# A two-layer latent transformer with expert lookup: part of the second mixer's input projection placed inside the expert steps of the first layer

### What is the reference?

```python
# layer 1 mixer (GLA); h = rmsnorm(x, norm_mix) * (1 + scale) + shift, for latent and context
q, k, v, r, g_f, g_b = jnp.split(h @ w_in, GLA_SPLITS, axis=-1)      # 1024 -> 512, 512, 1024, 1024, 16, 16
log_decay(g, i) = jax.nn.log_sigmoid(g @ gate_w[i] + gate_b[i]) / 16   # per direction i
# chunks of 64 tokens, state S, context first and then the latent, in both directions:
b = jnp.cumsum(gc, axis=3)
k_end = kc * jnp.exp(b_end - b);  decay_end = jnp.exp(b[:, :, :, -1, :])
S = decay_end * S + k_end^T v;    q_dec = qc * jnp.exp(b);  k_inv = kc * jnp.exp(-b)
out = q_dec S + mask(q_dec k_inv^T) v
y = (rmsnorm(out, head_gain) * silu(r)) @ w_out

# expert feed-forward, after each mixer (layer 0: context and latent, layer 1: latent)
act = gelu(h . u[expert]);  out = sum over 128 experts of gate * act * v[expert]
```

### What was edited?

A context or latent tile that is finished early is projected early. Tiles 2 and 3 (context, final after phase 0) and tile 0 (latent, final at step 9 of phase 1) are normalised, modulated and transposed during phase 1, and their products with blocks 1, 2, 3 and 6 of the weights (k, v, gates) run there too, two of eight k slices at a time, between picks 128 and 234 of 256. After phase 1 there remain tile 1 for every block, and tile 0 for blocks 0, 4 and 5. The weight ring brings blocks 1, 2, 3 and 6 during phase 1 and then all seven blocks again. The gate products, the exponentials and logarithms of the gates and the first direction's decay sums are interleaved with the remaining products, and the barrier between the projection and `gla` is gone. Both sets of shift and scale rows now come by the SyncE queue during the expert phases. The context's k and v lie in the third slot of the weight ring, so the query weights of phase 2 are loaded only once the second direction's context updates have read them. The diff, cut to its core; what is left out is the same split of the old helper functions and the new places of q, k, v and r:

```diff
-    stream("gla_in", gla_w_in[0], GLA_IN)
+    stream("gla_pre", gla_w_in[0], GLA_IN, (1, 2, 3, 6))
+    stream("gla_in", gla_w_in[0], GLA_IN, (0, 6, 1, 2, 3, 4, 5))
...
-        mod_loads = key_loads[0] + 16
-        gla_loads = mod_loads + 16 * 3
+        gla_loads = key_loads[0] + 16 * 3
...
+        gla_turns = {34: 2, 50: 3, 146: 0}
+        pre_jobs = {128: (1, 2), 136: (1, 3), 144: (2, 2), 152: (2, 3), 164: (1, 0), 172: (2, 0), 188: (3, 2),
+                    196: (3, 3), 204: (3, 0), 212: (6, 2), 220: (6, 3), 228: (6, 0)}
+        pre_bank = {job: 5 + i % 2 for i, job in enumerate(pre_jobs.values())}
...
+            def gla_pieces(name, n, t, j, ks):
+
+                cols = min(WBLK, GLA_IN - n * WBLK)
+                w = wait_weights(pe, name, n)
+                b = open_bank(pe, (name, n, t), j) if ks[0] == 0 else bank[j]
+                for k in ks:
+                    mm = pe.matmul(b[:, 0:cols], hT0[:, k, t * P:(t + 1) * P], w[:, k, 0:cols],
+                                   start=(k == 0), stop=(k == KC - 1))
+                if ks[-1] == KC - 1:
+                    mm.then_inc(bank_filled[j], 1)
+                    weights_done[name, n] = turn[name, n, t]
+
+            def pre_work(x):
+
+                if x - 9 in gla_turns:
+                    turn_tile("hT1", ffn_in, gla_turns[x - 9], (7, 5))
+                for piece in range(4):
+                    if x - 2 * piece in pre_jobs:
+                        n, t = pre_jobs[x - 2 * piece]
+                        if piece == 0 and n == 1:
+                            for half in range(2):
+                                wait_drained(pe, ("hT1", t, half))
+                        gla_pieces("gla_pre", n, t, pre_bank[n, t], range(2 * piece, 2 * piece + 2))
+
+            def gla_project():
+
+                def job(n, t, j):
+                    gla_pieces("gla_in", n, t, 4 + j, range(KC))
+
+                job(0, 0, 0)
+                turn_tile("hT1", ffn_in, 1)
+                for half in range(2):
+                    wait_drained(pe, ("hT1", 1, half))
+                job(6, 1, 1)
                 pe.wait_ge(pool_loads, gla_loads)
+                for t in (2, 3, 0):
+                    wait_drained(pe, ("gla_pre", 6, t))
+                wait_drained(pe, ("gla_in", 6, 1))
                 for d in range(2):
                     b = open_bank(pe, ("gateT", d), d)
                     for t in range(TILES):
                         mm = pe.transpose(b[0:RANK, t * P:(t + 1) * P], gate_low[:, t, d * RANK:(d + 1) * RANK], ident)
                     mm.then_inc(bank_filled[d], 1)
+                job(0, 1, 0)
                 for d in range(2):
                     wait_drained(pe, ("gateT", d))
-
+                gate_products(0, (0, 1))
+                job(1, 1, 1)
+                gate_products(0, (2, 3))
+                job(2, 1, 0)
+                gate_products(1, (0, 1))
+                job(3, 1, 1)
+                gate_products(1, (2, 3))
+                job(4, 0, 0)
+                decay_sums(0, 0)
+                job(4, 1, 1)
+                decay_sums(0, 1)
+                job(5, 0, 0)
+                decay_sums(0, 2)
+                job(5, 1, 1)
+                decay_sums(0, 3)
+
+            def gate_products(d, tiles):
+
+                for t in tiles:
+                    j = t % 2
+                    b = open_bank(pe, ("z", d, t), j)
+                    pe.matmul(b[:, :], gate_lowT[0:RANK, d, t * P:(t + 1) * P], gate_w[0:RANK, d, :],
+                              start=True, stop=True).then_inc(bank_filled[j], 1)
+
+            def decay_sums(d, t):
+
+                c_incl, c_rest = (C_UPPER, C_LOWER)[d], (C_LOWER_STRICT, C_UPPER_STRICT)[d]
+                pe.wait_ge(decay_ready, count.next("decay"))
+                if t < LAT_TILES:
+                    b = open_bank(pe, ("b", d, t), 2)
+                    pe.matmul(b[:, :], cst[:, c_incl:c_incl + P], log_decay(d, t),
+                              start=True, stop=True).then_inc(bank_filled[2], 1)
+                b = open_bank(pe, ("rest", d, t), 3)
+                pe.matmul(b[:, :], cst[:, c_rest:c_rest + P], log_decay(d, t),
+                          start=True, stop=True).then_inc(bank_filled[3], 1)
+
...
-                turn_rows("hT1", h_gla, range(TILES))
-                project("gla_in", gla_hT, GLA_IN, gla_tiles)
-                if end_stage("pe", pe):
-                    return
+                gla_project()
...
             for n, (name, b, src, cols) in enumerate(blocks):
                 before = slot_before[n]
-                if (name, b) == ("gla_in", 0):
-                    query_read(1, PEER_HEADS - 1)
-                elif before is not None:
+                if (name, b) == ("gla_pre", 2):
+                    query_read(1, PEER_HEADS - 2)
+                elif (name, b) == ("gla_pre", 3):
+                    sp.wait_ge(h_ready, 2 * TILES + LAT_TILES)
+                    shift_and_scale(1, 0, 0)
+                if before is not None:
                     weights_read(*blocks[before][0:2])
...
+                    sp.wait_ge(h_ready, 2 * TILES)
+                    shift_and_scale(1, 0, 1)
...
-                    sp.wait_ge(h_ready, 2 * TILES)
-                    shift_and_scale(1, 0, 0)
                 if (name, b) == ("out1", 1):
+                    j, m = turn["kv", 1, max(i for i, u in enumerate(gla_updates(1)) if u[1] == "ctx")]
+                    sp.wait_ge(bank_filled[j], m + 1)
...
+            def pre_work(x):
+
+                if x in gla_turns:
+                    t = gla_turns[x]
+                    act.wait_ge(y_free, 3 if t == 0 else 2)
+                    squares_of(ffn_in, t)
+                if x - 4 in gla_turns:
+                    roots_of(1, gla_turns[x - 4])
+                if x - 11 in gla_turns:
+                    turn_tile("hT1", hT0, gla_turns[x - 11])
+                if x - 9 in pre_jobs:
+                    gla_copy("gla_pre", *pre_jobs[x - 9])
...
+            def gla_project():
+
+                tile_squares(ffn_in, 1)
+                gla_copy("gla_in", 0, 0)
+                turn_tile("hT1", hT0, 1)
+                gla_copy("gla_in", 6, 1)
                 for d in range(2):
                     b = wait_bank(act, ("gateT", d))
                     act.activation(gate_lowT[0:RANK, d, :], bank[b][0:RANK, :], ACT.Copy).then_inc(bank_drained[b], 1)
-
+                gla_copy("gla_in", 0, 1)
+                gate_exps(0, (0, 1))
+                gla_copy("gla_in", 1, 1)
+                gate_exps(0, (2, 3))
+                gate_lns(0)
+                gla_copy("gla_in", 2, 1)
+                gate_exps(1, (0, 1))
+                gla_copy("gla_in", 3, 1)
+                gate_exps(1, (2, 3))
+                gate_lns(1)
+                gla_copy("gla_in", 4, 0)
+                decay_exps(0, 0)
+                gla_copy("gla_in", 4, 1)
+                decay_exps(0, 1)
+                gla_copy("gla_in", 5, 0)
+                decay_exps(0, 2)
+                gla_copy("gla_in", 5, 1)
+                decay_exps(0, 3)
+
...
-                shift_and_scale(1, 0, 1)
-                for cond in range(2):
-                    gate(1, 2, cond)
-
-                wait_bank(pool, ("hT1", TILES - 1, 1))
+                gate(1, 2, 0)
                 load(gate_w[0:RANK, :, :], gla_gate_w[0].rearrange("d r n -> r d n"))
                 load(gate_bias.rearrange("p a b -> p (a b)"), row(gla_gate_b[0].rearrange("d n -> (d n)"), 2 * KD))
                 load(head_gain, row(gla_head_gain[0], DV))
-                if end_stage("pool", pool):
-                    return
...
+            def pre_work(x):
+
+                if x - 2 in gla_turns:
+                    row_mean(1, D, gla_turns[x - 2])
+                if x - 6 in gla_turns:
+                    t = gla_turns[x - 6]
+                    dve.wait_ge(root_ready, count.next("root"))
+                    link(dve.reciprocal(stat[:, 24 + t:25 + t], stat[:, 16 + t:17 + t]))
+                    dve.wait_ge(late_rows, 16 * (3 if t == 0 else 2))
+                    link(dve.scalar_tensor_tensor(ffn_in[:, t, :], xs[:, t, :], stat[:, 24 + t:25 + t],
+                                                  mod_rows[:, 0, 1, :], ALU.mult, ALU.mult))
+                    dve.tensor_tensor(ffn_in[:, t, :], ffn_in[:, t, :], mod_rows[:, 0, 0, :],
+                                      ALU.add).then_inc(h_ready, 1)
+
...
-                for t in range(TILES):
-                    if t < LAT_TILES:
-                        modulate_tile(h_gla, t, late_rows, 16 * 2)
-                    else:
-                        modulate_tile(h_gla, t, pool_loads, mod_loads)
-                if end_stage("dve", dve):
-                    return
+                modulate_tile(ffn_in, 1, late_rows, 16 * 3)
```

More of the change, by code:

```diff
@@ L125, in build, with stream @@
     blocks = []
-    def stream(name, w, n):
-        for b in range(-(-n // WBLK)):
+    def stream(name, w, n, order=None):
```

(94 more changed lines are left out.)

4 lines of the change are left out of this document (1 added, 3 removed).

### What did one profiled run look like?

How to read it: one execution, slowest core, us unless ns; L and a number is a source line. 1 busy time by engine, 2 the same in 40 slices (tenths; PEclk the granted TensorE clock), 3 DMA queues, 4 the chain that set the end, 5 groups by cost and what they waited for, 6 DMA issues and landing times.

```text
span 2834.2 us, 28763 instructions
## 1 busy us (share of the span) xinstructions
PE 1998.7 (71%) x9697; PEld 776.4 (27%) x9697; DVE 1685.9 (59%) x4065; ACT 612.9 (22%) x1604; POOL 1646.2 (58%) x1603
## 2 busy tenths in 40 slices
PE   3988867887767666767655656898785666656565
PEld 0434433443221122322111111445442222111110
DVE  2166499898644568878554443105639888654443
ACT  0133223232311221212121211103021222112121
POOL 2000167777777777777777775000107777777774
PEclk8999978887878778888567677896787788766767
DMA  9157489999999999999999998212019999999997
GB/s 348 54 219 302 153 326 381 395 402 402 380 406 407 409 409 404 400 397 397 397 409 409 409 409 345 99 62 89 1 62 371 389 402 393 397 407 409 407 406 301
DMA packets 280832, 932.78 MB, mean 329 GB/s; under 512 B 28209, under 2 KB 52801, under 8 KB 279793
## 3 DMA queue, kind: packets, MB, share of 16 engines
q0 software_dynamic: 225808, 820.59, 73.6%
q1 hardware_dynamic: 54880, 110.37, 10.7%
HBM read 929.70 MB, written 1.15 MB: 328 GB/s over the span
## 4 chain that ended last, share of the span: by engine, by line
POOL 31%; PE 24%; DMA 15%; DVE 14%; issue 14%; ACT 2%; DVEq 0%; SPq 0%; POOLq 0%; ACTq 0%
POOL work L1415 16%; POOL work L1406 15%; PE bank L587 8%; DMA work<-in_peer_v,work 8%; DMA work<-in_peer_u,work 6%; PE bank L888 5%; DVE work L1959 4%; PE bank L852 3%; PE bank L530 2%; DMA wring<-in_ada_w 1%; PE bank L805 1%; PE bank L623 1%; DVE att_stat L1629 1%; DVE bank L1930 0%; DVE picks_u L1861 0%
## 5 line engine op out<-in xcount | busy, mean ns | idle before, releaser
L888 PE MATMUL bank<-work,diag 64*64 64x512 f32 x6144 | 1041.8, 780 | 663.3 <-DMA work<-in_peer_v,work 401.1
L1959 DVE CUSTOM_DVE_ANT_0 work<-work 128x1024 f32<-128x1024 f32 x768 | 934.8, 1225 | 593.3 <-DMA work<-in_peer_u,work 586.6
L1406 POOL DMA_INDIRECT work<-in_peer_u,work x768 | 804.4, 1047 | 245.0 <-issue 231.9
L1415 POOL DMA_INDIRECT work<-in_peer_v,work x768 | 797.7, 1039 | 254.7 <-issue 207.9
L888 PEld LDWEIGHTS bank<-work,diag 64*64 64x64 f32 x6144 | 214.6, 160 | 1364.8 <-DMA work<-in_peer_v,work 890.5
L1275 ACT ACTIVATE diag<-cst,mod_rows 128x64 f32<-128x64 f32 x768 | 219.5, 339 | 446.4 <-PE bank L888 231.6
L852 PE MATMUL bank<-wring,work 128*128 128x256 f32 x768 | 222.6, 453 | 4.6 <-ACT work L1063 4.0
L587 PE MATMUL bank<-wring,work 128*128 128x512 f32 (+1 forms) x544 | 218.4, 565 | 1.1 <-ACT work L1063 1.1
L852 PEld LDWEIGHTS bank<-wring,work 128*128 128x128 f32 x768 | 174.2, 233 | 90.2 <-issue 60.5
L1387 POOL DMA_DIRECT2D mod_dram<-work x12 | 6.8, 570 | 265.1 <-DVEq L1537 185.7
L587 PEld LDWEIGHTS bank<-wring,work 128*128 128x128 f32 x544 | 101.7, 198 | 117.4 <-issue 117.4
(11 more groups left out here) (215 smaller groups left out, 1874.4 us busy)
## 6 DMA issues: line engine op xcount, KB each, us to landing
wring<-in_ada_w SPq DMA_DIRECT2D x24, 2048.0 KB, 10.6
wring<-in_peer_wq SPq DMA_DIRECT2D x24, 1024.0 KB, 15.2
work<-in_peer_u,work POOLq DMA_INDIRECT x768, 8.9
work<-in_peer_v,work POOLq DMA_INDIRECT x768
wring<-in_gla_w_in SPq DMA_DIRECT2D x6, 2048.0 KB, 7.8
wring<-in_attn_w_out SPq DMA_DIRECT2D x4, 2048.0 KB, 14.8
wring<-in_attn_w_in SPq DMA_DIRECT2D x3, 2048.0 KB, 13.0
mod_rows<-mod_dram POOLq DMA_DIRECT2D x4, 1024.0 KB, 4.8
```

The source lines that it names most:

```text
L888: mm = pe.matmul(bank[2 * s + r][c0:c0 + HALF, :], diag[rows, n % DIAGS, :], v_rows[rows, n % RING, half * WBLK:(half + 1) * WBLK], start= ...
L1406: pool.indirect_dma_start(u_rows[:, n % RING, :], None, expert_u, bass.IndirectOffsetOnAxis(idx[:, g % KEPT, k:k + 1], 0)).then_inc(u_in[n ...
L1415: pool.indirect_dma_start(v_rows[:, n % RING, :], None, expert_v, bass.IndirectOffsetOnAxis(idx[:, g % KEPT, k:k + 1], 0)).then_inc(v_in[n ...
L1959: dve.tensor_tensor_reduce(u_rows[:, m % RING, :], u_rows[:, m % RING, :], ffn_in[:, tiles[i // PEER_HEADS], :], 1.0, 0.0, ALU.mult, ALU.a ...
```

### How long did it take before?

| what | value |
| --- | --- |
| time, median of 3 runs | 2848.52 us (2843.17 to 2852.24) |
| profiled execution | 2836.0 us, its span 2834.2 us |
| busy share of the span | PE 71%, DVE 59%, POOL 58%, ACT 22% |
| DMA | 932.78 MB, mean 329 GB/s |
| chain that ended last | POOL 31%, PE 24%, DMA 15%, DVE 14%, issue 14% |
| mean granted clock of TensorE | 0.785 of full speed |

### What happened to the run time?

Faster: a run takes 3.2% less time than it did.

| | before | changed |
| --- | --- | --- |
| time, median (lowest to highest) | 2850.38 us (2843.17 to 2868.02, 4 runs) | 2761.11 us (2755.68 to 2777.94, 4 runs) |
| ratio of the times, 95% interval | | 0.9678 (0.9640 to 0.9716) |
| span of the profiled execution | 2834.2 us | 2760.9 us |
| DMA bytes | 932.78 MB | 938.69 MB |

The kernel is 89 us faster by the medians (81 to 103 us by the interval), against 77 forecast. Its profiled span is 73 us shorter; the profiled execution of before was a quick one (2836.0 us, where the 18 other executions of that kernel took 2843.2 to 2872.3).

What follows compares the result with a forecast made beforehand. DMA engines were taken to bound phase 1 and TensorE the stretch between the gathers. 90 us saved there less 13 us for added loads gave 77 us less: 2771 us, range 2750 to 2799 us.

Steps and rivals of the forecast that it cites:

- 77 forecast: Whole kernel: net gain of 77 us, from 90 us less in the gap minus 13 us of added loads.
- 13 us for 5.2 MB of extra loads: Phase 1: about 4.2 MB of weights and 1 MB of shift and scale rows more cost 13 us at 409 GB/s.
- nothing for the extra matmuls: Phase 1: moved products fit beside TensorE's 167 busy us of 280, so no time is charged.
- The rival: Phase 1: product pieces between combines hold back v rows' buffers, gathers lose 130 us, about 2890 us; slower given 0.03.
- The moved work: Phase 1: the moved products take about 65 us at the projection's speed.
- 105 to 107 us: Last combine to second mixer's end sums: some 105 to 107 us in place of 196, 90 us less.
- the gate products and decay sums: Between the gathers, on TensorE: gate products 14.5 us, decay sums about 10 us, of which the k_end part 6.0.
- The nine wide jobs: Between the gathers: nine wide jobs remain on TensorE until the first direction's sums are done, 63 us.
- the wait for block 1 of the weights: After phase 1: about 5 us, as block 1 loads only after block 0 is spent and lands in 7.8 us.
- The barrier and the tail of phase 1: After the last combine: 7 us for the tail of phase 1 and its barrier.
- Phase 2, which the sum took as unchanged: After the end sums: the scans, the output product and phase 2 follow as before.

### Why was the prediction right, and where its terms were off?

**Main cause.** The kernel is 89 us faster (2850.4 to 2761.1 us) because nine wide products (each one tile of 128 tokens times one 512-column block) and three small ones no longer stand between the gathers of phase 1 and those of phase 2, where TensorE sets the time and the DMA engines are busy 22% of it, but run beside gathers that fill the DMA engines and leave TensorE a third of its time. With these products put back behind phase 1, and all else as changed, the gap, from phase 1's last dot product to phase 2's first, was 359.9 us as against 287.5: 72.4 of the 97.0 us that it lost by the change (384.5 before). The expert steps gave back 17.0 us in that kernel, so the move is worth 55 us net by the stretches; its median was 65 us above the changed kernel's.

**The second part.** With the gates and decay sums put behind all products again, and the moved products left in phase 1, the gap was 21.2 us longer than the changed kernel's. Before the change they took 35.6 us by themselves; between the products they cost TensorE 14.0 us of busy time. The remaining 3.4 us of the 97.0 (97.0 - 72.4 - 21.2) are the net of what the tiles' modulation and turning and the barrier gave (24.7 us from the last combine to the first product before, 6.95 after) and of what the changed order costs, above all the new wait of 8.0 us for block 1; no run took these apart.

**The price in phase 1.** The prediction charged 13 us for 5.2 MB of extra loads at 409 GB/s, since the DMA engines were full, and nothing for the extra matmuls. Measured: phase 1 9.4 us longer with 4.4 MB more, phase 0, where one set of shift and scale rows is now loaded, 3.8 us longer with 1.0 MB more: 13.2 us. The second figure is soft, as phase 0 took 703.5 to 710.7 us over the seven profiles with the new loads, and of the kernel before there is one profile; that the two add up to the forecast so closely is in part luck. That it is bytes and not matmuls is shown from both sides. With three quarters of the moved multiplications left out phase 1 lasted 700.7 us in place of 700.5; with 10.6 MB of loads added it lasted 728.3. With 6.2 MB fewer bytes, seven eighths of three weight blocks left out, it was only 7.4 us shorter, at a lower rate than in all other kernels (400 GB/s instead of 404 to 405). Of the shortfall 3.9 us lie in picks 128 to 160, in which no kernel loads weights (85.4 us at 385 GB/s as against 81.5 at 408); what slowed them isn't known. Picks 160 to 224 settle the question: 163.7 us before, 176.1 in the changed kernel with 4.3 MB of weights loaded there, 176.1 with three quarters of the moved multiplications left out, and 171.9 with 1.8 MB of the weights left out. The Trainium skill, DMA: Bandwidth & Descriptors, "Issuing engines are not separate DMA queues", says that DMAs run on the same 16 engines and interleave, whichever engine started them; the trace agrees, as SyncE's weight loads took their time from GpSimd's gathers, at about 380 GB/s for the added ones.

**Why the matmuls were free.** The rival was that pieces of products between the combines would hold back the v rows' buffers and cost up to 130 us. TensorE went from 444 to 493 busy us of phase 1, in the picks of the moved products from 167 to 215 of 280, and the DMA share stayed at 1.03. The moved work, put at about 65 us by the prediction, is 93 busy us (83.3 + 9.7) in the changed kernel, yet TensorE's busy time rose by only 49: with more work the granted clock of phase 1 rose from 0.74 to 0.80, and the matmuls of the combines (the sums of weighted v rows) ran in less time. TensorE's groups from 1340 us to the end of phase 1, before:

```profile
L888 PE MATMUL bank<-work,diag 64*64 64x512 f32 x1252 | 241.7, 874 | 164.0 <-DMA work<-in_peer_v,work 117.0 <-ACT diag L1275 46.9
```

and in the changed kernel:

```profile
L964 PE MATMUL bank<-work,diag 64*64 64x512 f32 x1268 | 210.9, 761 | 116.3 <-DMA work<-in_peer_v,work 71.9 <-ACT diag L1397 44.4
L769 PE MATMUL bank<-wring,work 128*128 128x512 f32 x144 | 83.3, 707 | 0.0
L769 PE MATMUL bank<-wring,work 128*128 128x32 f32 x48 | 9.7, 333 | 0.0
```

The combines take 761 ns a matmul and no longer 874, 31 us less in all, and TensorE's idle time before them falls from 164 to 116 us: the products filled time in which it had waited for v rows. With three quarters of the moved multiplications left out both fell back most of the way, to 834 ns and 153 us, at a granted clock of 0.75.

**The sum of the gap.** Forecast: 105 to 107 us from phase 1's last combine to the second mixer's end sums, 90 less than before; measured 99.3, 96.4 less. The term that was mis-sized is the gate products and decay sums, taken as 14.5 and 10 us from rows of a stretch with a granted clock of 0.54. They measured 7.9 and 6.1 us, as between the products the clock is 1.00; behind all products again, at 0.68, they measured 12.8 and 9.8. Two terms went the other way. The nine wide jobs took 69.1 us and not 63: the first, after 5.9 us of idle TensorE, took 9.5 us at a granted clock of 0.74, and the one after 6.1 us without block 1 took 10.1 at 0.70, where the others took 6.9 to 7.1. And the wait for block 1 of the weights, put at 5 us, was 8.0 in the chain, of which a pair of gate products hid 1.9. The barrier and the tail of phase 1 took 6.95 us, 7 forecast.

**The clock.** The two slow jobs are those that follow 6 us of idle TensorE, and their 0.74 and 0.70 are mixtures of the levels 1.2 and 2.4 GHz; the 51 us without a break before the end sums ran at 2.4 GHz throughout. The Trainium skill, TensorE: Matmul & The Clock Gate, "What's actually happening", says that the default state is the slow one and activity releases it; the traces agree, in both directions, for gate products that cost 14.5 us alone and 7.9 between products.

**The total.** 96.4 us gained up to the end sums and 13.2 paid make 83, against 77 forecast and 89 by the medians (81 to 103 by the interval). The gain was 6 us larger than forecast and the price as forecast; beside the medians it counts that the one profiled execution of before was a quick one, 14 us below its median. Phase 2, which the sum took as unchanged, measured 667.0 us before and 677.2 and 684.5 in two profiles of the changed kernel, but 664.7 with three quarters of the moved multiplications left out. Of the first 10.2 us 8.4 lie in picks 128 to 160, where no weights are loaded; whether some of this belongs to the change stays open. The medians leave little room for it: 83 us less 10 or 17 would be 73 or 66, below the interval of the first comparison (81 to 103 us) and of a second one with the same kernel (0.9633 to 0.9739, or 74 to 105 us).

### What carries over to other kernels?

When one stage fills the DMA engines and the next one TensorE, move matmuls whose inputs are ready early into the first, in small pieces, and price them by the bytes that they load a second time: here 6.4 MB for 72 us of TensorE. Price small matmuls at the clock of the place that they move to, not of the place that they leave. A weight ring of two slots shows where a slot comes free only just before its next block is needed: block 1, which could be loaded only once block 0 was spent, came 8 us after that in all four profiles whose chain was followed (the changed kernel twice, the one with the products put back, the one with the gates behind all products). The later blocks, each used by one job of 7 us, were not waited for with gate products between the jobs, and for 1.0 us in all without them.

### What did the runs show of the hardware?

- Extra matmuls can be partly paid for by the clock: 93 us of them in phase 1 raised TensorE's busy time by 49 us, at a granted clock of 0.80 in place of 0.74.
- After an idle stretch of 6 us the next job, otherwise 7 us, took 9.2 to 10.1 us in two profiles of the changed kernel.
- In a stage that the DMA engines fill, equal work did not repeat to better than some per cent: 32 picks of phase 0 with the same program and no weight loads took 81.2 to 87.8 us over seven profiles, and phase 2, in part with other expert indices, 664.7 to 684.5 us over eight.
